# Recurrence: the next turn's operands, pairs and flips set between the state steps, low-rank products into levels 1 and 2

## The chip, the cores and the metric

The kernel runs on one core of a Trainium2 chip. Its engines are TensorE (PE in the profile, its weight loads PEld), VectorE (DVE), ScalarE (ACT), GpSimd (POOL) and SyncE (SP), which here only issues transfers. The metric is the device time of one execution in microseconds, lower is better.

## The reference, cut to what matters

A decoder layer over 1024 positions of width 1024. The change concerns one of its four token mixers, RWKV-7 time mixing with four heads of 64:

```python
def step(S, inp):
    r_t, w_t, k_t, v_t, kk_t, a_t = inp
    sa = jnp.einsum('bhij,bhj->bhi', S, -kk_t)
    S = (S * w_t[:, :, None, :] + sa[..., :, None] * (kk_t * a_t)[:, :, None, :]
         + v_t[..., :, None] * k_t[..., None, :])
    return S, jnp.einsum('bhij,bhj->bhi', S, r_t)
```

The decay w and the rate a come from low-rank products, `tanh(wd) @ w2` and `ad @ a2`, the output gate g from `sigmoid(gd) @ g2`; kk is the normalised key. Behind the scan each head's output is normalised, scaled, given a bonus and gated. Projections, attention and a mixture of experts stand before and after it.

## The kernel before

The recurrence runs in four turns (`TURNS`, m = 0 to 3) of 256 positions, each of four chunks of 64. A turn does, for its eight (chunk pair, head) blocks at once:

1. Operands on VectorE (`operands`, lines 1977 to 1988): `Bt`, `KR[0]`, `KR[1]`, `Kt`, `rk` and the chunk decays `pend`; the last is the semaphore `w_ops`.
2. Pairs on TensorE (`pairs`): 16 products of 64x128 of `Bt` with `KR`, and the same of `Kt`. VectorE masks them into `ab` (`w_ab`) and `ak`. `flip_in` turns `Bt`, `Kt` and `KR[0]` by transposes; ScalarE copies them out (`w_tka`). `centred` makes v without its mean, ScalarE copies it to `vt_`.
3. Five levels that invert a triangular block matrix by doubling. In a level TensorE multiplies `bl` by `xx`, VectorE subtracts from the identity into `t1` (line 2023), TensorE multiplies `xT` and `t1`, ScalarE copies `xx` and `xT` back. GpSimd makes `bl` (line 678). Level 1 starts from the first factor `xT` (line 2014), turned by 16 identity products.
4. The transition: `uz`, then products that VectorE adds up to `G` and `re_` (lines 2040, 2042; `w_re`), then products of `bt`, `uz`, `kt`, `vt_` that wait for both.
5. Four state steps, one a chunk: TensorE multiplies `G` by the state, ScalarE scales it into the next state (`w_S`), and TensorE makes the chunk's output, which ScalarE copies to `yb` (`w_y`).

Work of other turns lies beside that. In turn m the levels hold the output norm of turn m - 1 (sums in level 1, `turn_flip` in level 3, `turn_back` in level 4; then VectorE's `finished`, lines 1992 to 1998) and the preparation of turn m + 1: rates and decays (`rates`, `log_decays`, `decays`), and the key norm (`turn_sums` in level 4, `turn_flip` and `turn_back` behind level 5). Between the state steps stand the low-rank products `loras` of turn m + 2.

Every engine takes its instructions in the written order and waits with semaphores; nothing reorders them. The eight banks of the accumulation memory are shared by hand, so a product can wait for a copy that empties its bank. All matmuls have line 792 (the helper `mm`), all transposes by the identity line 1085, all ScalarE operations line 1434. The names REG_P, REG_W, REG_Y and REG_S in the profile are memory regions that hold many of these tensors; REG_S holds the states and `G`. One fp32 product shows as two matmuls and two weight loads, a transpose as one of each.

## Time and profile before

| what | value |
|---|---|
| timed runs, median (lowest to highest) | 873.74 us (872.42 to 874.85) |
| the profiled execution's span | 873.2 us |
| TensorE busy | 815.8 us, 93% |
| VectorE, ScalarE, GpSimd busy | 460.3, 240.4, 278.8 us |
| the four turns, by pairs of turn m to pairs of turn m + 1 | 36.2, 34.3, 33.5 us, the last 33.8 to its end |
| TensorE's granted clock in the turns | 1.00 of full speed |

The recurrence takes some 138 us of the span, from 340 to 478. The chain that ended last stays on TensorE through most of what comes later. No data transfer of size runs in turns 1 to 3 (the transfer engines are busy 2% there). In the timeline a row is a run of equal instructions: its start, the time from the first one's start to the last one's end, engine and line, operation, out<-in, shape, count, and in brackets the engine's idle time before it with what ended it.

### The profile page before, as it was taken

Reading aid. Unit: us, or ns where it says so; the run is one execution under the profiler, and the core shown is the slowest. Engines: PE = TensorE matmul, PEld = TensorE weight load, DVE = VectorE, ACT = ScalarE, POOL = GpSimd, SP = SyncE. Lnnn points to the kernel's source line nnn. Section 1 sums busy time; section 2 is a strip of 40 time slices with the busy share of each in tenths; the row PEclk is TensorE's granted clock in tenths of the full one; section 3 lists DMA queues with packets and bytes.
Section 4 is the critical chain, followed back from the end, with each engine's and each line's share of the span. In section 5 each row is a group of like instructions: output and inputs, shape, how many; then the busy total and the mean of one; then the engine's idle time right before and its main releaser. Section 6 shows DMA issues by size and latency. Waiting matters only on the chain. (4 is left out here: it accounts for less than half of the span.)

```text
span 873.2 us, 17369 instructions
## 1 busy us (share of the span) xinstructions
PE 815.8 (93%) x7175; PEld 544.7 (62%) x7175; DVE 460.3 (53%) x1154; ACT 240.4 (28%) x581; POOL 278.8 (32%) x267
## 2 busy tenths in 40 slices
PE   8999999999999999799888999999999999999950
PEld 8557544544444355777777455555788888888830
DVE  3750478887830136467664244434645555454534
ACT  6220111112200143455543112221233223232214
POOL 5810000000499501452741100000135565543332
PEclk9999999999999999999999999999999999999995
DMA  9934433445111123000000881112889989888639
GB/s 315 324 90 135 145 120 121 139 158 172 37 38 36 27 70 133 18 3 4 4 4 20 308 325 48 49 73 96 325 296 301 303 285 273 277 267 261 206 73 367
DMA packets 79719, 136.35 MB, mean 156 GB/s; under 512 B 17213, under 2 KB 51226, under 8 KB 79642
## 3 DMA queue, kind: packets, MB, share of 16 engines
q1 hardware_dynamic: 69338, 118.44, 39.0%
q0 software_dynamic: 10304, 16.82, 8.2%
q8 instruction: 57, 0.93, 0.5%
q14 instruction: 20, 0.16, 0.1%
HBM read 124.18 MB, written 29.92 MB: 176 GB/s over the span
## 5 line engine op out<-in xcount | busy, mean ns | idle before, releaser
L792 PE MATMUL banks<-REG_W 128*128 128x512 f32 (+2 forms) x832 | 274.6, 499 | 0.9 <-DVE pend L1988 0.5
L792 PEld LDWEIGHTS banks<-REG_W 128*128 128x128 f32 (+1 forms) x832 | 125.9, 182 | 135.3 <-issue 133.8
L792 PE MATMUL banks<-REG_W,REG_Y 128*128 128x512 f32 x256 | 118.3, 599 | 1.4 <-DVE REG_Y L2236 1.1
L1434 ACT ACTIVATE REG_P<-banks 128x256 f32<-128x256 f32 (+2 forms) x126 | 53.5, 463 | 156.8 <-PE banks L792 137.7
L792 PE MATMUL banks<-REG_P 64*64 64x64 f32 (+3 forms) x2752 | 79.5, 230 | 13.1 <-issue 8.9
L792 PEld LDWEIGHTS banks<-REG_P 64*64 64x64 f32 (+1 forms) x2752 | 67.6, 135 | 23.0 <-issue 16.4
L1434 ACT ACTIVATE REG_Y<-banks,mod,s 128x128 f32<-128x128 f32 x136 | 51.2, 457 | 85.8 <-PE banks L1386 85.8
L792 PEld LDWEIGHTS banks<-REG_W,REG_Y 128*128 128x128 f32 x256 | 45.6, 191 | 44.3 <-issue 44.2
L792 PEld LDWEIGHTS banks<-REG_Y,REG_P 128*128 128x128 f32 (+1 forms) x616 | 63.1, 181 | 7.0 <-issue 7.0
L792 PE MATMUL banks<-REG_Y,REG_P 128*128 128x128 f32 (+1 forms) x616 | 66.6, 276 | 0.1
L636 POOL TENSOR_TENSOR REG_P<-REG_P 128x1040 f32<-128x1040 f32 x2 | 4.8, 2390 | 175.8 <-DVE REG_P L1801 175.8
L792 PE MATMUL banks<-REG_Y,REG_W 128*128 128x128 f32 x512 | 59.9, 275 | 0.2 <-DVE REG_Y L2105 0.2
L792 PEld LDWEIGHTS banks<-REG_Y,REG_W 128*128 128x128 f32 x512 | 58.4, 192 | 1.1 <-DMA REG_W<-in_moe_w_down 1.1
L1715 DVE SCALAR_TENSOR_TENSOR REG_Y<-REG_P,cc,REG_Y 128x256 f32<-128x256 f32 x112 | 54.3, 485 | 4.0
L729 POOL DMA_INDIRECT y_d<-REG_Y,tbl x22 | 34.9, 1589 | 60.0 <-DVE REG_Y L2244 60.0
L678 POOL TENSOR_TENSOR REG_P<-REG_P,lmask 128x512 f32<-128x512 f32 x20 | 26.3, 1322 | 79.7 <-DVE REG_P L2014 79.7
L792 PE MATMUL banks<-REG_P,REG_Y 128*128 128x512 f32 x112 | 51.4, 592 | 0.0
L2105 DVE TENSOR_SCALAR REG_Y<-banks,s,mod 128x128 f32<-128x128 f32 x136 | 46.2, 403 | 2.0 <-PE banks L1386 2.0
L579 POOL TENSOR_SCALAR ss<-ss 128x1 f32<-128x1 f32 x16 | 3.6, 224 | 135.9 <-ACT REG_P L1434 127.8
L2233 DVE SCALAR_TENSOR_TENSOR REG_Y<-REG_Y,banks 128x128 f32<-128x128 f32 x33 | 9.5, 288 | 70.8 <-ACT REG_Y L1434 70.8
L2244 DVE SCALAR_TENSOR_TENSOR REG_Y<-banks,tbl,gtb 128x512 f32<-128x512 f32 x46 | 32.4, 746 | 19.2 <-PE banks L792 19.2
L1434 ACT ACTIVATE REG_Y<-banks 128x128 f32<-128x128 f32 (+2 forms) x43 | 14.8, 345 | 88.4 <-PE banks L792 76.5
(295 smaller groups left out, 1108.1 us busy)
## 6 DMA issues: line engine op xcount, KB each, us to landing
REG_P<-in_w_ada SPq DMA_DIRECT2D x20, 1024.0 KB, 6.2
REG_W<-in_w_in SPq DMA_DIRECT2D x17, 512.0 KB
REG_P<-in_moe_w_gate SPq DMA_DIRECT2D x17, 512.0 KB, 8.3
REG_W<-in_moe_w_gate SPq DMA_DIRECT2D x16, 512.0 KB, 6.4
REG_W<-in_moe_w_up SPq DMA_DIRECT2D x16, 512.0 KB, 10.7
REG_W<-in_moe_w_down SPq DMA_DIRECT2D x16, 512.0 KB, 16.7
REG_P<-in_moe_w_up SPq DMA_DIRECT2D x14, 512.0 KB, 14.9
REG_P<-in_moe_w_down SPq DMA_DIRECT2D x12, 512.0 KB, 21.2
```

What stands on the lines that cost most here:

```text
L579: ch.step(gp.tensor_scalar(sj, sj, EPS, None, ALU.add))
L636: ch.step(gp.tensor_tensor(zc, zc, yc, ALU.mult))
L678: gp.tensor_tensor(bl[:, l % 2], ab[:, :, 0, :], lmask[:, l:l + 1, :].to_broadcast([P, 8, CH]), ALU.mult)\
L729: gp.indirect_dma_start(out=y_d[:, :], out_offset=bass.IndirectOffsetOnAxis(ap=at, axis=0), in_=yo[b], in_offset=None, bounds_check=last_r ...
L792: return pe.matmul(o_, l, r, start=start, stop=stop, skip_group_check=True)
L1434: return act.activation(o_, i_, f, **kw)
L1715: last = stt(dst, src[:, k], cc[:, k:k + 1], dst, ALU.mult, ALU.add)
L2105: last = ts(dst[:, k, :], PS[bank][:, (k - 4) * P:(k - 3) * P], s2[:, k:k + 1], mod[:, M_SH2 + k:M_SH2 + k + 1], ALU.mult, ALU.add)
L2233: ch.step(stt(a1[:, par, :], th[:, par, :], 1.0, PS[2 + par][:, 0:P], ALU.add, ALU.mult))
L2244: last = stt(yo[b][:, h * 512:(h + 1) * 512], PS[4 + 2 * par + h][:, :], gate(TURN[e] if isinstance(e, int) else e), gtb[:, 1, h * 512:(h ...
```

## The change

- VectorE. `operands` is split. `key_operands` (`Bt`, `KR[0]`, `Kt`) runs before the sums `G` and `re_`, behind key work that moved into level 4; `row_operands` (`KR[1]`, `pend`) and `row_keys` (`rk`) run behind `re_`. The masks and the first factor of turn m + 1 (`entered`) close turn m. Scaling the raw keys and scaling the normalised outputs go to ScalarE, so `finished` becomes `unit_rows` in level 4 and `gated_rows` behind level 5; the latter waits for ScalarE (`w_aff`).
- ScalarE. `rates` is done in two parts, behind the identity products' copies and behind level 1; `out_gate` behind level 3; `decays` and the new `scaled_rows` behind level 4, ahead of level 5's copies; `keys_scaled` behind `squash`; the copies of turned operands (`turned`) between the last state copies.
- TensorE. Pairs of `Bt` of turn m + 1 behind step 2, two flips behind step 3, pairs of `Kt`, the third flip and `centred` behind step 4, in banks 4 to 7. `loras` parts 0 and 1 in front of level 1, parts 2 and 3 in level 2, a turn later than before. The key norm is turned in level 5 and its back product stands ahead of `uz`.

GpSimd's and SP's instructions keep their order. The diff, cut:

```diff
+            def transitions(m):
+                pe.wait_ge(s["w_ops"], m + 1)
+                if m > 0:
+                    pe.wait_ge(s["w_bon"], m)
+                    pe.wait_ge(s["w_gg"], m + 1)
+                pairs(Bt, m, "w_abp", (4, 5) if m > 0 else (0, 1))
+
+            def entered(m):
+                pe.wait_ge(s["w_ab"], 2 * m + 2)
+                pairs(Kt, m, "w_akp", (4, 5))
+                pe.wait_ge(s["w_tka"], 3 * m + 1)
+                flip_in(6, lambda p, tk: KR[:, p, 0, tk], 0)
+                pe.wait_ge(s["w_tka"], 3 * m + 2)
+                centred(m, 7)
...
+                if tail and more:
+                    for part in range(2):
+                        loras(m + 1, part)
 
                 for l in range(1, 6):
...
+                    if tail and more and l == 2:
+                        for part in range(2, 4):
+                            loras(m + 1, part)
...
+                    if more and l == 5:
...
+                        turn_flip(front_norm(m + 1))
...
+                if more:
+                    turn_back(front_norm(m + 1))
                 wait("w_w1", 1, 1)
...
-                wait("w_G", 2, 2)
                 wait("w_re", 2, 2)
...
-                        elif m + 2 < TURNS:
-                            loras(m + 2, 2 * n + c)
-                        elif more:
-                            centred(m + 1, 4, range(2 * n + c, 2 * n + c + 1))
-                        else:
+                        elif more and (n, c) == (0, 1):
+                            transitions(m + 1)
+                        elif more and (n, c) == (1, 0):
+                            flip_in(6, lambda p, tk: Bt[:, p, tk], 0)
+                            flip_in(7, lambda p, tk: Kt[:, p, tk], 0)
+                        elif not more:
                             beside(1, 4)
-                if m + 2 < TURNS:
-                    centred(m + 1, 4)
+                if more:
+                    entered(m + 1)
...
+            def scaled_rows(m):
+                act.wait_ge(s["w_nbu"], tail_norm(m))
+                for p in range(2):
+                    last = fn(yb[:, p], yb[:, p], ACT.Identity, scale=pc[:, R_LNG + p:R_LNG + p + 1],
+                              bias=pc[:, R_LNB + p:R_LNB + p + 1])
+                last.then_inc(s["w_aff"], 1)
...
+                    if l == 1 and more:
+                        rates(m + 1, (1,))
...
+                    if l == 3 and tail and more:
+                        out_gate(m + 1)
+                    if l == 4 and more:
+                        decays(m + 1)
+                    if l == 4 and tail:
+                        scaled_rows(m - 1)
...
-                if more:
-                    decays(m + 1)
                 if m + 2 < TURNS:
                     squash(m + 2)
+                    act.wait_ge(s["w_re"], 2 * m + 1)
+                    keys_scaled(m + 2)
...
+            def unit_rows(m):
+                tt(by_half(yb), by_half(yb), back(tail_norm(m)), ALU.mult).then_inc(s["w_nbu"], 1)
+
+            def gated_rows(m):
+                dve.wait_ge(s["w_aff"], m + 1)
+                ch.step(tt(yb, yb, bon[:, m % 2], ALU.add))
+                tt(yT[:, 6:8, m * W2:(m + 1) * W2], yb, gate_rows(m), ALU.mult).then_inc(s["w_yT"], 1)
...
-                if more:
-                    keys_scaled(m + 1)
                 for l in range(1, 6):
...
+                    if tail and l == 4:
+                        unit_rows(m - 1)
                     if more and l == 4:
                         key_norm(m + 1)
-                if tail:
-                    finished(m - 1)
+                        wait("w_tok", 3, 3)
+                        keys(m + 1)
+                        keys_finished(m + 1)
                 if more:
                     norm_turned(front_norm(m + 1))
-                    keys(m + 1)
+                if tail:
+                    gated_rows(m - 1)
+                if more:
+                    normed_keys(m + 1)
+                    key_operands(m + 1)
                 for c in range(2):
                     wait("w_rgp", 2, c + 1)
...
                 if more:
-                    normed_keys(m + 1)
+                    row_operands(m + 1)
...
                 if more:
-                    keys_finished(m + 1)
-                    operands(m + 1)
+                    entered(m + 1)
```

TensorE, end of turn 1, before: the third and the fourth state step (products on REG_S), the low-rank products behind each (lor), then `centred` (cen), the pairs of `Bt` (REG_W 64x128), three flips, the pairs of `Kt`.

```order
L792 MATMUL banks<-REG_S 64x64 x4
L792 MATMUL banks<-REG_P,REG_S 64x64 x4
L792 MATMUL banks<-lt,lor 128x256
L792 MATMUL banks<-REG_S 64x64 x4
L792 MATMUL banks<-REG_P,REG_S 64x64 x4
L792 MATMUL banks<-lt,lor 128x256
L792 MATMUL banks<-cen,REG_P 128x128 x4
L792 MATMUL banks<-REG_W 64x128 x16
L1085 MATMUL banks<-ident,REG_W 128x128 x4
L1085 MATMUL banks<-ident,REG_P 128x128 x4
L1085 MATMUL banks<-ident,REG_W 128x128 x4
L792 MATMUL banks<-REG_W,REG_P 64x128 x16
```

The same place in after, from the second state step on.

```order
L792 MATMUL banks<-REG_S 64x64 x4
L792 MATMUL banks<-REG_P,REG_S 64x64 x4
L792 MATMUL banks<-REG_W 64x128 x16
L792 MATMUL banks<-REG_S 64x64 x4
L792 MATMUL banks<-REG_P,REG_S 64x64 x4
L1090 MATMUL banks<-ident,REG_W 128x128 x4
L1090 MATMUL banks<-ident,REG_P 128x128 x4
L792 MATMUL banks<-REG_S 64x64 x4
L792 MATMUL banks<-REG_P,REG_S 64x64 x4
L792 MATMUL banks<-REG_W,REG_P 64x128 x16
L1090 MATMUL banks<-ident,REG_W 128x128 x4
L792 MATMUL banks<-cen,REG_P 128x128 x4
```

The pairs of `Bt` and two flips moved ahead of the last steps, the low-rank products left this place.

ScalarE, level 4 of turn 1 to the end of `uz`, before, with the semaphores that a row waits for: copies of `xx` (w_x2p) and `xT` (w_x2t), `uz`, and the exponentials of `decays` (w_L).

```order
L1434 ACTIVATE REG_P<-banks 128x256 [waits w_x2p] x2
L1434 ACTIVATE REG_P<-banks 128x256 [waits w_x2t] x4
L1434 ACTIVATE REG_P<-banks 128x512 [waits w_uzp] x2
L1434 ACTIVATE REG_W<-REG_W 128x512 [waits w_L]
L1434 ACTIVATE REG_W<-REG_W 128x512 x2
```

After:

```order
L1463 ACTIVATE REG_P<-banks 128x256 [waits w_x2p] x2
L1463 ACTIVATE REG_P<-banks 128x256 [waits w_x2t] x2
L1463 ACTIVATE REG_W<-REG_W 128x512 [waits w_L]
L1463 ACTIVATE REG_W<-REG_W 128x512 x2
L1463 ACTIVATE REG_W<-REG_W,pc 128x256 [waits w_nbu]
L1463 ACTIVATE REG_W<-REG_W,pc 128x256
L1463 ACTIVATE REG_P<-banks 128x256 [waits w_x2t] x2
L1463 ACTIVATE REG_P<-banks 128x512 [waits w_uzp] x2
```

Five passes stand between level 4's and level 5's copies of `xT`, which were neighbours.

VectorE, turn 1, behind level 5, before: `finished` (L1992 to L1998), the turned key norm, two key scalings, then `G` (L2040).

```order
L1992 TENSOR_TENSOR REG_W<-REG_W,banks 128x512 [waits w_nrb]
L1995 TENSOR_SCALAR REG_W<-REG_W,pc 128x256 [waits w_nbu]
L1995 TENSOR_SCALAR REG_W<-REG_W,pc 128x256
L1997 TENSOR_TENSOR REG_W<-REG_W,REG_P 128x512 [waits chain_dve]
L1998 TENSOR_TENSOR REG_Y<-REG_W,REG_Y 128x2x256 [waits chain_dve]
L1937 COPY nrT<-banks 128x128 [waits w_nrt]
L1966 TENSOR_SCALAR REG_P<-REG_W,hp 128x256 [waits w_tha]
L1966 TENSOR_SCALAR REG_P<-REG_W,hp 128x256
L2040 TENSOR_TENSOR REG_S<-banks,identq 128x2x128 [waits w_rgp]
```

After: the key norm, `gated_rows` (L2066, L2067), normalised keys (L2031), key operands (L2036 to L2039), `G` (L2119).

```order
L1993 COPY nrT<-banks 128x128 [waits w_nrt]
L2066 TENSOR_TENSOR REG_W<-REG_W,REG_P 128x512 [waits w_aff]
L2067 TENSOR_TENSOR REG_Y<-REG_W,REG_Y 128x2x256 [waits chain_dve]
L2031 TENSOR_TENSOR REG_W<-REG_W,banks 128x512 [waits w_nrb]
L2036 TENSOR_TENSOR REG_W<-REG_W 128x512 [waits w_exp,w_nbu]
L2037 TENSOR_TENSOR REG_W<-REG_W 128x512 [waits chain_dve]
L2038 TENSOR_TENSOR REG_W<-REG_W 128x2x256
L2039 TENSOR_TENSOR REG_P<-REG_P,REG_W 128x512
L2119 TENSOR_TENSOR REG_S<-banks,identq 128x2x128 [waits w_rgp]
```

The normalised keys and three key operands, which stood behind `re_`, now stand ahead of `G`; the output's own norm and scaling left this place.

## Rows read from the trace of the kernel before

**Rows 1.** The page: its head, and the queue of instruction transfers (packets, MB, share).

```profile
span 873.2 us, 17369 instructions
...
q8 instruction: 57, 0.93, 0.5%
```

**Rows 2.** Timeline, TensorE: first state steps, one second step, first products of level 1.

```profile
370.40 0.45 PE L792 MATMUL banks<-REG_S 64*64 64x64 f32 x8
...
381.80 1.09 PE L792 MATMUL banks<-REG_P 64*64 64x64 f32 x30
...
404.27 0.45 PE L792 MATMUL banks<-REG_S 64*64 64x64 f32 x8
...
416.10 1.09 PE L792 MATMUL banks<-REG_P 64*64 64x64 f32 x30
...
439.40 0.45 PE L792 MATMUL banks<-REG_S 64*64 64x64 f32 x8
...
440.47 0.45 PE L792 MATMUL banks<-REG_S 64*64 64x64 f32 x8
...
449.58 1.09 PE L792 MATMUL banks<-REG_P 64*64 64x64 f32 x30
```

**Rows 3.** Timeline, the crossing from turn 1 to turn 2.

```profile
407.69 0.52 ACT L1434 ACTIVATE REG_S<-banks,pend 128x64 f32<-128x64 f32 x2 [0.72 <-PE banks L792]
...
409.66 1.16 PE L792 MATMUL banks<-cen,REG_P 128*128 128x128 f32 x8
...
410.75 1.10 PE L792 MATMUL banks<-REG_W 64*64 64x128 f32 x32
...
411.79 0.66 PE L1085 MATMUL banks<-ident,REG_W 128*128 128x128 f32 x4
...
414.70 1.28 PE L792 MATMUL banks<-identq,REG_P 64*64 64x64 f32 x32 [0.35 <-DVE REG_P L2014]
```

**Rows 4.** Timeline, low-rank products between the state steps of turn 1.

```profile
406.56 0.48 PE L792 MATMUL banks<-lt,lor 32*128 32x256 f32 x1
...
406.56 0.48 PE L792 MATMUL banks<-REG_P,lor 32*128 32x256 f32 x1
...
407.80 0.70 PE L792 MATMUL banks<-lt,lor 64*128 64x256 f32 x2
```

**Rows 5.** Timeline, TensorE in levels 2 and 3 of turn 2.

```profile
421.45 2.18 PE L792 MATMUL banks<-REG_P 64*64 64x64 f32 x87 [0.69 <-issue]
...
425.48 1.79 PE L792 MATMUL banks<-REG_P 64*64 64x64 f32 x60 [0.68 <-issue]
```

**Rows 6.** Timeline, from level 4's copies on, turn 1 and (last row) turn 2.

```profile
394.42 1.40 ACT L1434 ACTIVATE REG_P<-banks 128x256 f32<-128x256 f32 x4 [2.83 <-PE banks L792]
...
400.06 1.66 ACT L1434 ACTIVATE REG_W<-REG_W 128x512 f32<-128x512 f32 x3
...
401.44 0.42 DVE L2040 TENSOR_TENSOR REG_S<-banks,identq 128x256 f32<-128x256 f32 x1 [0.43 <-PE banks L792]
...
402.44 0.41 DVE L2042 TENSOR_TENSOR REG_P<-banks,REG_W 128x256 f32<-128x256 f32 x1
402.47 0.91 ACT L1434 ACTIVATE REG_W<-REG_P,pc 128x256 f32<-128x256 f32 x2
...
405.47 0.69 DVE L1981 TENSOR_TENSOR REG_W<-REG_W 128x512 f32<-128x512 f32 x1
...
406.20 0.69 DVE L1982 TENSOR_TENSOR REG_W<-REG_W 128x512 f32<-128x512 f32 x1
...
406.81 0.68 DVE L1983 TENSOR_TENSOR REG_W<-REG_W 128x512 f32<-128x512 f32 x1
...
429.80 1.40 ACT L1434 ACTIVATE REG_P<-banks 128x256 f32<-128x256 f32 x4 [2.54 <-PE banks L792]
```

**Rows 7.** Timeline, VectorE and GpSimd in front of level 1 (turn 1; last row turn 3).

```profile
380.43 2.55 POOL L678 TENSOR_TENSOR REG_P<-REG_P,lmask 128x512 f32<-128x512 f32 x2 [17.43 <-DVE REG_P L2014]
...
381.46 1.66 DVE L1913 TENSOR_SCALAR REG_W<-REG_P,pc 128x256 f32<-128x256 f32 x2
...
450.30 0.89 DVE L2023 TENSOR_TENSOR REG_P<-identq,banks 128x256 f32<-128x256 f32 x2 [0.97 <-PE banks L792]
```

More of the change, by code:

```diff
@@ L1008, in loras @@
                         mm(PS[6][:, at], lor[0:32, wide], lt[0:32, :])
-                        mm(PS[7][:, at], lor[32:64, wide], pT[32:64, B_LORA, PAD + m * W2:PAD + (m + 1) * W2])
+                        last = mm(PS[7][:, at], lor[32:64, wide], pT[32:64, B_LORA, PAD + m * W2:PAD + (m + 1) * W2])
+                        if p == 1:
+                            last.then_inc(s["w_lwa"], 1)
                 for p in range(2):
@@ L1145, in turn @@
                 wait("w_x1", 1, 1)
-                wait("w_ab", 2, 2)
-                blocks(1, 0, xT, lambda i, r: identq[r, :], "w_xp")
-                wait("w_ak", 2, 1)
-                blocks(4, 1, xT, lambda i, r: identq[r, :], "w_xp")
+                if tail:
+                    pe.wait_ge(s["w_S"], 4 * m)
+                else:
+                    wait("w_ab", 2, 2)
+                blocks(2 if tail else 1, 0, xT, lambda i, r: identq[r, :], "w_xp")
+                if not tail:
+                    wait("w_ak", 2, 1)
+                blocks(3 if tail else 4, 1, xT, lambda i, r: identq[r, :], "w_xp")
+                if tail and more:
+                    for part in range(2):
+                        loras(m + 1, part)
                 for l in range(1, 6):
@@ L1158, in turn @@
                         wait("w_bl", 5, l)
-                        if l == 1:
+                        if l == 1 and tail:
+                            pe.wait_ge(s["w_y"], 2 * m)
+                        elif l == 1:
                             wait("w_ak", 2, 2)
@@ L1173, in turn @@
                         if tail:
+                            wait("w_ak", 2, 2)
                             turn_sums(tail_norm(m - 1), sqt, tail_squares(m - 1))
@@ L1537, in squash, with rates @@
                 last.then_inc(s["w_sq"], 1)
-            def rates(m):
+            def rates(m, parts=range(2)):
                 if m > 0:
                     act.wait_ge(s["w_ops"], m)
-                for i, (dst, done) in enumerate(((lw, "w_th"), (aa, "w_tha"))):
-                    act.wait_ge(s["w_lora"], m + 1)
+                for i in parts:
+                    dst, done = ((lw, "w_th"), (aa, "w_tha"))[i]
+                    act.wait_ge(s["w_lwa"], m + 1)
                     for p in range(2):
@@ L1574, in turn @@
                     squares(m - 1)
-                for i, (dst, bank) in enumerate(((bt, 2), (kt.rearrange("p n (h d) -> p (n h) d", d=HD), 3), (wk[:, :, 1, :], 5))):
-                    wait("w_tok", 3, i + 1)
-                    fn(dst, PS[bank].rearrange("p (i d) -> p i d", d=HD)).then_inc(s["w_tka"], 1)
                 if not tail:
+                    for i, bank in enumerate((2, 3, 5)):
+                        turned(0, i, bank)
                     centred(0, 2)
-                for n, bank in enumerate((1, 4)):
+                for n, bank in enumerate((2, 3) if tail else (1, 4)):
                     wait("w_xp", 2, n + 1)
@@ L1583, in turn @@
                 if more:
-                    rates(m + 1)
+                    rates(m + 1, (0,))
+                if more and not tail:
+                    keys_scaled(1)
                 for l in range(1, 6):
@@ L2016, in turn, with wait @@
                     wait("w_akp", 2, q + 1)
-                    masked(ak, q, (4, 0)[q]).then_inc(s["w_ak"], 1)
-                if more:
-                    keys_scaled(m + 1)
+                    masked(ak, q, ((4, 5) if m > 0 else (4, 0))[q]).then_inc(s["w_ak"], 1)
+            def turn(m):
+                def wait(name, per, k):
+                    dve.wait_ge(s[name], m * per + k)
+                more, tail = m + 1 < TURNS, m > 0
                 for l in range(1, 6):
@@ L2063, in _ @@
             projected(17, 1)
-            operands(0)
+            key_operands(0)
+            row_operands(0)
+            row_keys(0)
             v1, v_mu = pT[:, B_V + 1, PAD:PAD + T], pc[:, R_MU + B_V + 1:R_MU + B_V + 2]
```

96 lines of the change are left out of this document (53 added, 43 removed).

## The prediction

> **What bounds the kernel now.** I read the page first: one execution of 873.2 us [rows 1]. The median of the timed runs, 873.74, lies 0.5 above that, so a change of the span is carried to the median as it stands. Then the timeline of the recurrence. A turn has two halves. From the first state step to level 1 of the next turn, which I call the crossing, few products run and engines wait for one another; the marks are the first product on REG_S of a turn and the first products of level 1 [rows 2]. The crossings take 381.80 - 370.40 = 11.4, 416.10 - 404.27 = 11.8 and 449.58 - 439.40 = 10.2 us. In the other half, levels 1 to 5 and the products behind them, TensorE runs nearly without pause; where it pauses the releaser is "issue", nothing the profile shows [rows 5]. Two such restarts, 421.45 and 425.48, lie 4.0 us apart. The reader is to see that a crossing is full of waits that work could fill, and that the levels are not. What follows the recurrence waits for its end and moves with it.
>
> **The crossing, worked for the changed order.** T0 is the first state step. Without a filler that is late, steps follow every 440.47 - 439.40 = 1.07 [rows 2]: product, ScalarE's copy of the state (0.52 for its two [rows 3]), product. Step 2 stands at 1.07. Its own products take about 0.6, then the pairs of Bt: they stood 411.79 - 410.75 = 1.04 ahead of the flips [rows 3], so step 3 starts at 2.7. The two flips behind it, some 0.5 each by the 0.66 of the first with its drain [rows 3], put step 4 at 4.3. The pairs of Kt run from 4.9 to 5.95, the third flip to 6.4. Then centred, which waits until ScalarE has emptied bank 7: state copy from 4.8, the y copy, one copy of 128x512 (0.6; three exponentials of that size take 1.66 [rows 6]), done about 6.1, so that it doesn't wait. It takes 410.75 - 409.66 = 1.09 [rows 3], and the identity products start at 7.5. Their other condition, the first transition factor from VectorE, came 414.70 - 410.75 = 3.95 after the start of the Bt pairs, and VectorE was the releaser [rows 3]; now that is 1.7 + 3.95 = 5.6, hidden. Level 1 followed 416.10 - 414.70 = 1.4 later [rows 2, 3]. That gives 8.9, plus 0.4 because ScalarE now squares y (a 128x512 pass, 0.6 likewise) between the copy of v and the copy that level 1 waits for: 9.3 for the crossing 2 to 3, 0.9 less than before.
>
> The crossings 0 to 1 and 1 to 2 also get four of the low-rank passes in front of level 1. A pass of 256 columns starts 0.35 behind another (0.70 for two [rows 4]); those of 32 rows run two at a time on different partitions, so parts 0 and 1 take four slots, 1.3 to 1.4, of which the 0.4 just named is hidden: 9.9 to 10.0. Against 11.4 and 11.8 this is 1.5 and 1.9 less. **Crossings together: -4.3.** Bounds: -6.3 if the passes hide wholly behind ScalarE's copies, -1.2 if bank 7 or the late copies cost one more 1.07 step in each.
>
> **Level 2.** The other low-rank passes, four slots of 0.35 with all partitions, stand between the level's first products and its second. VectorE's subtraction covers little of that. Turn 1: +1.4. In turn 2 the pause of 0.69 "issue" before 421.45 falls into this level [rows 5] and should take up half or more, since such a pause is paid once by whatever is late: +0.5. On the other side VectorE no longer scales the keys before level 1. Its two passes ran from 381.46 for 1.66, to 383.1, while in turn 3, without them, the subtraction came 450.30 - 449.58 = 0.72 after the level's start [rows 2, 7]; in turn 1 that would be 382.5. So 0.6 is offered to three turns. I take none of it, since the next 4.0 us between two instruction pauses absorb it. **Together +1.9**, bounds 0 and +2.8 (both turns in full, no relief); with all of the relief kept, 1.8 less.
>
> **From level 4 to the first state step.** This is where the change costs. A is the end of ScalarE's four copies of level 4: 394.42 + 1.40 = 395.8 in turn 1, 429.80 + 1.40 = 431.2 in turn 2 [rows 6]. T0 came 8.45 and 8.2 after it [rows 2, 6]. Now ScalarE first takes the three exponentials, 1.66, and the two scaled rows of 128x256, for which the 0.91 of two such passes stands [rows 6]: free at A + 2.6. Level 5's copies, which followed at once, wait for that; through the products of uz and the gate the first sums G could be had at about A + 6.5.
>
> VectorE waits longer. Its gated_rows waits for the scaled rows, and behind it in its queue stand the normalised keys, the key operands and then G. From A + 2.65: two gated passes and the key pass, 0.7 each, to A + 4.7; the first key operand 406.20 - 405.47 = 0.73, since the next reads it, then three at 406.81 - 406.20 = 0.61 [rows 6]: G at A + 7.3. The four sums G and re took 402.44 + 0.41 - 401.44 = 1.41, and T0 came 404.27 - 402.85 = 1.42 behind them [rows 2, 6]. T0 = A + 10.1. **Turn 1: +1.65, turn 2: +1.9.** Turn 0 has no rows of an earlier turn to finish, so 0.9 + 1.4 fall away and its chain, A + 7.8, is shorter than turn 1's was: 0. Turn 3 prepares no operands: 0. Together +3.55; bounds +1.6 (only ScalarE's lateness counts) and +5.6 (level 5 late too, by the key work put in front of it).
>
> **Taken at nothing:** the row operands, bonus and row keys behind re, 0.6 to 0.7 each as the passes in [rows 6], so pend stands about 1.0 after re, before T0, and the bonus 0.3 after T0; the Bt pairs ask for both only at T0 + 1.7. If they were late by more than 1.4, steps 3 and 4 would shift by the rest. Turning the key norms (one flip, one back product) is moved from behind level 5 to beside its subtractions; these are 12 short products that TensorE ran anyway. GpSimd's queue and SP's keep their rows.
>
> **Sum:** -4.3 + 1.9 + 3.55 = +1.2: span 874.4, median 875.0. The work moved out of the crossing reappears in front of the state steps, where VectorE and ScalarE now are late.
>
> **What the skill says here.** The pauses in [rows 5] come with the instruction queue's 57 packets and 0.93 MB, 16 KB each [rows 1]. The Trainium skill, "Runtime: NRT & Kernel Launch", section "Instruction fetch mechanics", says fetching in 16 KiB blocks is mostly hidden since dispatch is slower than the refill. The trace disagrees, if these pauses are that refill. By the page the 0.6 would be kept in three turns and turn 2 would pay 1.4: the sum would be +0.3.
>
> **Rivals.**
> Faster: ScalarE's and VectorE's lateness in level 5 falls into instruction pauses that TensorE has there anyway, and the low-rank passes hide in them too. Crossings -4.3, level 2 +0.5, T0 half of +1.6: -3.0, median 870.7. For it: the pauses exist in every turn [rows 5]. Against: VectorE's chain to G is one dependent queue, and a TensorE pause doesn't shorten it.
>
> Slower: the key work in front of level 5 (two scalings, one 128x512 product, one 128x512 scaling) runs beside GpSimd's power and its products, and is slowed as the key scaling in front of level 1 was: 1.66 for two 128x256 passes beside GpSimd's products of 380.43 to 382.98 [rows 7], where ScalarE needs 0.91 for the like [rows 6]. With the product, 0.69 by its like [rows 6], and the last scaling, 0.4 to 0.7 (an estimate from these rows), that is 2.8 to 3.0, against 1.9 to 2.2 undisturbed; level 5's subtractions wait behind it, and A keeps its place while everything behind level 5 moves. It decides from the point where level 5's products are done before the key work is. Some 0.4 of that work stands behind the products already; with 0.9 more it is 1.3 in each of three turns on top of the sum: +5.1, median 878.8. The Trainium skill, "GPSIMD Engine Reference", section "1. Specifications", has GpSimd's SBUF interfaces shared with VectorE, in contention with its instructions in a 2-port mode or with two SBUF inputs. The 1.66 agrees in direction, and by the page the product with its two inputs would suffer as well.
>
> It doesn't do what it says: the operands come too late for the steps (pend or bonus), and the pairs still stand behind them. The crossings save nothing: +4.3 more, +5.5, median 879.2.
>
> **How the numbers follow.** Forecast, 873 to 877.5: 0.55. Faster rival: 0.17. Slower rival: 0.2. Late operands: 0.08. A measurement can tell about 0.3%, 2.6 us, so faster is below 871.1, slower above 876.4. Nearly all of the faster rival counts as faster, with a little left within; of the forecast about a fifth lies above 876.4. Faster 0.17, same 0.5, slower 0.33. The range leaves out the ends of both: 870.5 to 879. The likeliest case's own range, 873 to 877.5, holds most of both "same" and a part of "slower".
>
> **What would show it.** In the trace of after: crossings of 10, 10 and 9.3; the Bt pairs behind step 2 with no wait for VectorE; a pause of TensorE before its products of bt and uz, released by re; VectorE idle ahead of gated_rows, released by ScalarE; level 2 longer by the passes. Wrong if T0 stays 8.2 to 8.5 behind A, if level 2 is no longer than it was, or if level 5's subtractions come late.

## The result

The changed kernel took 866.96 us (median of 4 runs, 865.31 to 868.61) beside 873.08 (871.72 to 874.85) of the kernel before: ratio 0.9926, 95% interval 0.9902 to 0.9949. The same program, timed again beside other runs of the kernel before, took 867.85 beside 873.40, ratio 0.9940 (0.9922 to 0.9957). It is faster by 0.6 to 0.7%. Forecast were 875.0 and a range from 870.5 to 879, with 0.17 for faster. **The prediction missed on the side that it held least likely.**

The page of after, its head and the queue of instruction transfers (packets, MB, share), against [rows 1]:

```profile
span 866.8 us, 17377 instructions
...
q8 instruction: 57, 0.93, 0.4%
```

The span fell by 873.2 - 866.8 = 6.4, the median by 6.1. Where it went is read from the same marks as [rows 2]. Timeline of after, TensorE: the first products of level 1 (REG_P) and the first state steps (REG_S), in order of time:

```profile
345.90 0.80 PE L792 MATMUL banks<-REG_P 64*64 64x64 f32 x20
...
369.52 0.39 PE L792 MATMUL banks<-REG_S 64*64 64x64 f32 x6
...
378.68 1.09 PE L792 MATMUL banks<-REG_P 64*64 64x64 f32 x30
...
402.99 0.45 PE L792 MATMUL banks<-REG_S 64*64 64x64 f32 x8
...
412.14 0.56 PE L792 MATMUL banks<-REG_P 64*64 64x64 f32 x12
...
436.53 0.38 PE L792 MATMUL banks<-REG_S 64*64 64x64 f32 x5
...
445.09 0.39 PE L792 MATMUL banks<-REG_P 64*64 64x64 f32 x6 [0.40 <-ACT REG_P L1463]
...
466.40 0.27 PE L792 MATMUL banks<-REG_S 64*64 64x64 f32 x2
```

The crossings are 378.68 - 369.52 = 9.16, 9.15 and 8.56 instead of 11.40, 11.83 and 10.18: **-6.55**. The stretches from level 1 to the first state step, which I call the levels, are 23.62, 24.31, 24.39 and 21.31. Before, level 1 of turn 0 began at 346.12 and turn 3's first step at 472.37; with the marks of [rows 2] the levels were 24.28, 22.47, 23.30 and 22.79. Their sum went from 92.84 to 93.63: **+0.8**, where +5.45 had been forecast. The start moved by -0.22 and what follows the recurrence by -0.43. Together that is -6.4.

So the crossings gave 2.2 more than forecast, and the levels took 4.6 less. The second is the larger question.

Timeline of after, TensorE in the crossing from turn 1 to turn 2, against [rows 3]:

```profile
404.06 0.45 PE L792 MATMUL banks<-REG_S 64*64 64x64 f32 x8 [0.39 <-ACT REG_S L1463]
...
404.57 1.04 PE L792 MATMUL banks<-REG_W 64*64 64x128 f32 x30
405.45 0.40 PE L792 MATMUL banks<-REG_S 64*64 64x64 f32 x8
...
406.01 0.66 PE L1090 MATMUL banks<-ident,REG_W 128*128 128x128 f32 x4
...
407.03 0.45 PE L792 MATMUL banks<-REG_S 64*64 64x64 f32 x8
...
407.55 1.04 PE L792 MATMUL banks<-REG_W,REG_P 64*64 64x128 f32 x30
...
410.00 1.15 PE L792 MATMUL banks<-identq,REG_P 64*64 64x64 f32 x32
```

The pairs of Bt (404.57) and the flips (406.01) stand between the steps, no wait for VectorE in front of them. The identity products start 410.00 - 402.99 = 7.0 behind the first step.

Timeline of after, turn 1 from level 4's copies to the products in front of the state steps, against [rows 6]; three engines, put together:

```profile
391.70 1.40 ACT L1463 ACTIVATE REG_P<-banks 128x256 f32<-128x256 f32 x4 [1.98 <-PE banks L792]
392.98 1.68 ACT L1463 ACTIVATE REG_W<-REG_W 128x512 f32<-128x512 f32 x3
394.54 1.09 ACT L1463 ACTIVATE REG_W<-REG_W,pc 128x256 f32<-128x256 f32 x2
...
395.66 0.69 DVE L2066 TENSOR_TENSOR REG_W<-REG_W,REG_P 128x512 f32<-128x512 f32 x1 [1.61 <-ACT REG_W L1463]
...
400.25 0.41 DVE L2119 TENSOR_TENSOR REG_S<-banks,identq 128x256 f32<-128x256 f32 x1
...
401.71 1.16 PE L792 MATMUL banks<-REG_P 64*64 64x64 f32 x64 [0.98 <-DVE REG_P L2121]
```

This is the lateness that the prediction described, row for row: VectorE's gated rows wait 1.61 for ScalarE, the sums G start at 400.25, and TensorE waits 0.98 for re. With A, the end of level 4's copies on ScalarE, at 391.70 + 1.40 = 393.10 the first state step stands at A + 9.89; 10.1 was forecast, 8.45 was before. In turn 2 it is again 9.89 (A = 426.64), 8.2 before.

Timeline of after, TensorE in levels 1 and 2 of turn 1 (the norm's sums of squares, the products behind them, the low-rank passes, the products behind those):

```profile
379.63 0.60 PE L792 MATMUL banks<-ones,REG_W 64*64 64x1 f32 x29
380.05 1.18 PE L792 MATMUL banks<-REG_P 64*64 64x64 f32 x63
...
383.18 1.13 PE L792 MATMUL banks<-lt,lor 64*128 64x256 f32 x4
384.24 2.31 PE L792 MATMUL banks<-REG_P 64*64 64x64 f32 x96
```

The passes hold TensorE for 384.24 - 383.18 = 1.06, 1.4 was forecast. And yet the levels as a whole hardly grew: up to A, turn 1 got 0.40 longer (14.02 to 14.42) and turn 2 got 0.60 shorter (15.10 to 14.50).

### The profile page after: what moved, and what is told of

The parts are those of the page before. It is cut to its first block, busy times and chain, and to the rows that moved or that the text cites. A ratio compares the mean times of both kernels' runs of the same rounds, so it can differ in the third digit from the quotient of the medians.

```text
span 866.8 us, 17377 instructions
## 1 busy us (share of the span) xinstructions
PE 810.2 (93%) x7175; PEld 542.8 (63%) x7175; DVE 455.4 (53%) x1142; ACT 245.0 (28%) x593; POOL 278.4 (32%) x267
## 4 chain that ended last, share of the span: by engine, by line
PE 76%; DVE 10%; DMA 5%; issue 3%; ACT 3%; SPq 1%; POOL 1%; DVEq 0%; POOLq 0%; ACTq 0%
PE banks L792 71%; PE banks L1415 3%; DVE REG_Y L1771 3%; DMA REG_P<-in_w_ada 1%; ACT REG_W L1463 1%; ACT REG_P L1463 1%; DVE REG_P L2364 1%; DMA xn_d<-REG_P 1%; DMA REG_P<-y_d 1%; PE banks L1346 1%; DVE REG_W L1878 1%; DMA REG_Y<-xn_d,tbl 1%; DVE mx L1881 1%; PE banks L1090 1%; DMA y_d<-REG_Y,idx 1%
```

## The experiments

**Theory.** The gain is the filled crossing. The levels are held by the supply of TensorE's instructions (in the profile, pauses with releaser "issue"), so that work added there fills pauses that TensorE has anyway. Counted over the records of TensorE's stream, in which one of these small products is 4 entries (two weight loads, two products), the long pauses with releaser "issue" fall on every 256th entry, and follow one another in after by 3.7 to 4.15 us. From level 1 to the first state step of turn 1 stand 1611 entries before and 1620 after. **Rivals:** the levels are paid by work, and something else gave it back (VectorE freed of the key scaling; the places on which the 256th entries happen to fall); or the operands made earlier, not the order of TensorE, shortened the crossings.

In the table the levels and crossings are read from marks as above, and "median" is beside that of the kernel before on the same chip. The four kernels with products ahead of the recurrence follow in the text. In turn 0 of a_both, a_sums and a_ph128 TensorE's granted clock stood at its lower level of 1.2 GHz for 3.4 us, in that of a_work2 for 6.9, so turn 0 of these is not to be compared.

| kernel | crossings | levels, turns 0 to 3 | sum of levels | median / before |
|---|---|---|---|---|
| before | 11.40, 11.83, 10.18 | 24.28, 22.47, 23.30, 22.79 | 92.8 | |
| after | 9.16, 9.15, 8.56 | 23.62, 24.31, 24.39, 21.31 | 93.6 | 866.96 / 873.08 |
| a_again (after once more) | 9.15, 9.15, 8.56 | 23.55, 24.64, 24.09, 21.86 | 94.1 | 867.85 / 873.40 |
| a_late (fill behind step 4) | 10.82, 10.82, 10.23 | 23.40, 24.55, 24.75, 21.31 | 94.0 | 874.07 / 873.11 |
| b_keys (key scaling alone) | 11.40, 11.83, 10.18 | 24.26, 22.95, 22.10, 22.80 | 92.1 | 873.06 / 873.58 |
| a_lora1 (low-rank passes of 1 column) | 8.62, 8.63, 8.56 | 23.61, 24.00, 24.62, 21.58 | 93.8 | one run, 867.58 |
| a_both (lateness away) | 9.15, 9.15, 8.56 | 24.08, 23.77, 22.96, 21.58 | 92.4 | 867.42 / 873.11 |
| a_sums (fewer entries) | 9.15, 9.15, 8.56 | 23.97, 24.69, 24.50, 22.89 | 96.1 | 870.10 / 873.11 |
| a_work (+12 entries a turn) | 9.15, 9.15, 8.56 | 24.54, 25.23, 24.80, 22.19 | 96.8 | 871.87 / 873.40 |
| a_work2 (+16 entries) | 9.15, 9.15, 8.56 | 27.62, 25.62, 25.03, 23.33 | 101.6 | 871.45 / 872.94 |
| a_entries (+256 entries) | 9.15, 9.15, 8.56 | 27.62, 28.69, 28.52, 26.35 | 111.2 | 887.11 / 873.40 |
| a_entries2 (+256 entries) | 9.15, 9.15, 8.56 | 27.24, 28.14, 27.24, 25.28 | 107.9 | 882.30 / 872.94 |

**The fill undone (a_late).**

```
                         elif more and (n, c) == (0, 1):
-                            transitions(m + 1)
-                        elif more and (n, c) == (1, 0):
-                            flip_in(6, lambda p, tk: Bt[:, p, tk], 0)
-                            flip_in(7, lambda p, tk: Kt[:, p, tk], 0)
...
                 if more:
+                    transitions(m + 1)
+                    flip_in(6, lambda p, tk: Bt[:, p, tk], 0)
+                    flip_in(7, lambda p, tk: Kt[:, p, tk], 0)
                     entered(m + 1)
```

In the part of the edit that is left out here, ScalarE's copies of these two flips move behind the state copies as well.

> The changed kernel with one part undone: the pairs of Bt and the two flips of Bt and Kt stand behind state step 4 again instead of between the steps; everything else of the change stays. Theory (the filled steps are the gain): steps 1.07 us apart, step 4 at 3.2, pairs at 3.9, VectorE's two masks behind them, Kt's pairs at 6.2, identity products at 8.9, level 1 at about 11.0 us behind the first state step instead of 9.15, 9.15 and 8.55; 1.8 each, together 5 to 6 us, median 872 to 873. Rival (what shortened the crossing is that the operands are made earlier, the order on TensorE matters little): crossings longer by 0.6 each or less, median at most 869.

Timeline of a_late, TensorE, the crossing from turn 1 to turn 2:

```profile
403.91 0.45 PE L792 MATMUL banks<-REG_S 64*64 64x64 f32 x8
...
404.98 0.45 PE L792 MATMUL banks<-REG_S 64*64 64x64 f32 x8 [0.39 <-ACT REG_S L1461]
...
406.05 0.45 PE L792 MATMUL banks<-REG_S 64*64 64x64 f32 x8 [0.39 <-ACT REG_S L1461]
...
407.12 0.45 PE L792 MATMUL banks<-REG_S 64*64 64x64 f32 x8 [0.39 <-ACT REG_S L1461]
...
407.63 1.04 PE L792 MATMUL banks<-REG_W 64*64 64x128 f32 x30
...
410.08 1.10 PE L792 MATMUL banks<-REG_W,REG_P 64*64 64x128 f32 x32 [0.39 <-DVE REG_P L2072]
...
412.60 1.15 PE L792 MATMUL banks<-identq,REG_P 64*64 64x64 f32 x32
```

Three waits of 0.39 stand between the steps, and the identity products start 8.7 behind the first. The crossings are 1.67 each longer, the time 874.07: ratio to before 1.0009 (0.9992 to 1.0026). With everything else of the change kept, the gain is gone: **the filled steps are the gain**, and earlier operands without them are worth nothing that can be measured. Of the 6.55 that the crossings got shorter, the order of the steps is 5.0. The other 1.5 is there in a_late too, in the first two crossings, whose gaps held low-rank passes before [rows 4]; but with its levels 1.2 longer than before it doesn't show in the time.

**The key scaling alone (b_keys).** The kernel before; the two scalings leave VectorE and stand on ScalarE behind level 3's copies.

```
-                if more:
-                    keys_scaled(m + 1)
...
+                    if l == 3 and more:
+                        keys_scaled(m + 1)
```

> The kernel before with one part of the change alone: the scaling of the next turn's keys goes from VectorE ahead of level 1 to ScalarE behind its level 3 copies, where ScalarE idles some 2 us. Theory that VectorE's relief is part of the gain: VectorE's first subtraction of level 1 stands 0.72 us behind the level's start instead of 1.25 in turns 0 to 2, and level 1 to first state step gets 0.3 to 0.6 shorter in each of them: -1 to -1.7 us together, median 871.4 to 872.1. Rival (the next pause for instructions takes it back, as the prediction had it): the subtraction is earlier, and the stretches keep their length within 0.2 us, median 872.6 to 873.4.

Timeline of b_keys, VectorE's first subtraction of turn 1:

```profile
380.81 0.89 DVE L2027 TENSOR_TENSOR REG_P<-identq,banks 128x256 f32<-128x256 f32 x2 [0.97 <-PE banks L792]
```

It stands 380.81 - 380.09 = 0.72 behind the level's start, as both theories had it. Ratio 0.9997 (0.9983 to 1.0012): no gain that can be measured; in the trace turn 2 is 1.2 shorter and turn 1 is 0.5 longer. The prediction's "I take none of it" holds.

**The low-rank passes priced (a_lora1).** They write one column instead of 256 in turns 1 and 2; the rest of their results is left out.

> The changed kernel with the eight low-rank passes of turns 1 and 2 cut to one column each, so that their results are left out; the number of instructions stays. It prices the passes. The prediction's rule (a slot is paid on the path): level 1 to first state step shorter by about 1.0 us in turns 1 and 2 (24.32 and 24.39 now), crossings into turns 1 and 2 shorter by 0.6 (9.15, like the last one's 8.55). Theory that the levels are held by the supply of TensorE's instructions, 256 of them every 3.6 to 4.1 us: crossings shorter by 0.6, but the two stretches from level 1 to the first state step by less than 0.4, since the next pause grows by what the passes gave back.

Timeline of a_lora1, TensorE, level 2 of turn 1:

```profile
383.00 0.60 PE L792 MATMUL banks<-lt,lor 64*128 64x1 f32 x4
383.53 2.31 PE L792 MATMUL banks<-REG_P 64*64 64x64 f32 x96
```

The passes give back 1.06 - 0.53 in each place. In the crossings this is kept in full: 8.62 and 8.63 instead of 9.15. In the levels it is not: turn 1 -0.31, turn 2 +0.23, while two profiles of the unchanged program differ by 0.3 there (after, a_again). In turn 2 the pauses with releaser "issue" grew together from 1.3 to 2.1. The one timed run, 867.58, is too few to tell 1 us.

**Where the 256th entries fall (b_ph64, b_ph128, b_ph192, a_ph128).** 32, 64 or 96 small products ahead of the recurrence; nothing else changes.

```
+            for _ in range(32):
+                mm(PS[1][0:CH, 0:CH], ident[0:CH, 0:CH], ident[0:CH, 0:CH])
```

> The kernel before with 32 small products (64x64, some 1.04 us by the like rows) put into TensorE's stream ahead of the recurrence, so that every later instruction stands 64 places further on. Nothing in the recurrence changes. Counted in the trace, TensorE's pauses with releaser 'issue' fall on every 256th instruction of its stream, and the instruction queue's 16 KB packets start about 1.1 to 1.4 us behind each of them. Theory of instruction supply: the pauses move to other products, and a stretch from level 1 to the first state step, 24.28, 22.47, 23.30 and 22.79 us in turns 0 to 3, changes by 0.3 to 1.5 us in single turns, in either direction; turn 3 above all, whose 1.63 us pause inside level 2 to 3 goes or shrinks when the 256th place no longer falls into the identity products. The crossings change less, under 0.5. Rival (the pauses have other reasons, or are covered by the engines' waits anyway): all four stretches keep their length within 0.15 us, and the span is longer by the 1 us of the products or less.

> As with 64 places, but 64 products and 128 places, half of a 256 period. Instruction supply: the pauses stand 128 places earlier in the program than in the kernel before; single stretches from level 1 to the first state step differ from 24.28, 22.47, 23.30 and 22.79 by 0.3 to 1.5 us, and turn 3 comes out nearer to the 21.32 of the changed kernel. Rival: all stretches as before within 0.15 us, span longer by up to 2 us for the products.

> As with 64 places, but 96 products and 192 places. Instruction supply: again other stretches, single turns by 0.3 to 1.5 us; the four cases together (0, 64, 128, 192 places) show how far the recurrence, 126.25 us from level 1 of turn 0 to the first state step of turn 3, hangs on where the 256th instructions fall: a spread of 1 to 3 us. Rival: a spread under 0.3 us.

> The changed kernel with 32 small products ahead of the recurrence, 128 entries, half a period (in the kernel before 32 products moved the pauses by 128 places, where 64 had been counted). If the gain of the change hung on where the 256th entries happen to fall, the recurrence from level 1 of turn 0 to the first state step of turn 3 would come back from 120.5 towards 123 to 126 us. If it is the crossings, these stay 9.15, 9.15 and 8.55 within 0.4 each, single stretches of the levels change by up to 1.5 in either direction, and the recurrence stays within 119.5 to 121.8. The time itself is longer by the 3 us or so of the products.

The entries had been miscounted: the traces show 4 to a product, so that the shifts were 128, 256 and 384 places, and b_ph128 is the kernel before with a whole period, a control. It repeats the kernel before (levels 23.75, 22.75, 23.25, 22.50; the crossings the same to 0.01). Half a period moves single levels in b_ph64 and b_ph192 alike: turn 3 to 21.80 and 22.15 instead of 22.79, turn 2 to 24.68 and 24.09 instead of 23.30. The sums of the levels stay 93.1, 92.3 and 92.4. The crossings of b_ph64 and b_ph192 are 11.39, 11.40 and 9.97, together 0.65 shorter than before. In a_ph128 the levels are 23.95, 25.00, 24.88 and 21.62, and the crossings 9.15, 9.15 and 8.56. Its recurrence, from level 1 of turn 0 to the first step of turn 3, took 122.3 (120.5 in after). That is past the 119.5 to 121.8 expected if the crossings are the gain, and short of the 123 to 126 expected if the place of the pauses is. The four profiled runs took 877.98, 883.26, 882.75 and 874.63, mostly since the products ahead delay level 1 of turn 0 (to 348.5, 353.8 and 356.2 in the first three, 349.9 in the last). So the place of the pauses decides which turn is long, up to 1.4 us; it doesn't make the 6.5 of the crossings. It does decide a part of what is kept of them: crossings and the levels of turns 1 to 3 together gain 4.5 to 5.1 in the change as it stands (after and a_again beside before), and 3.4 to 3.9 half a period further on (a_ph128 beside b_ph64 and b_ph192). These are single profiles.

Turn 3, where the change adds nothing to the levels, shows one such shift. Timeline of before, TensorE in levels 2 and 3 of turn 3, then the like rows of after:

```profile
455.87 1.34 PE L792 MATMUL banks<-REG_P 64*64 64x64 f32 x41 [1.42 <-issue]
```

```profile
450.27 1.62 PE L792 MATMUL banks<-REG_P 64*64 64x64 f32 x49 [0.30 <-issue]
```

1.1 of the 1.5 that turn 3 got shorter is this pause. The instruction queue's packet nearest to level 1 started 0.2 before it in the kernel before and 1.2 before it in after. Turn 3 is short in a_again and a_ph128 too (21.86, 21.62).

**The lateness taken away (a_both).**

```
-                    if l == 4 and more:
+                    if l == 3 and more:
                         decays(m + 1)
...
-                if tail:
+                if tail and not more:
                     gated_rows(m - 1)
...
                     row_keys(m + 1)
+                if tail and more:
+                    gated_rows(m - 1)
```

> The changed kernel with its lateness between level 4 and the first state step taken away: ScalarE's three exponentials stand behind its level 3 copies, where it idles 1.98 us, instead of behind level 4's; VectorE finishes the earlier turn's rows (two 128x512 passes) behind the next turn's row keys instead of ahead of the key operands. Theory of the prediction's term (the first state step is late because VectorE makes the sums G and re late, 0.98 us of TensorE's wait in turn 1): G at about 399.4 instead of 400.25, the first state step 0.8 to 1.2 us earlier in turns 1 and 2 and 0 to 0.5 in turn 0, together -1.6 to -2.9, median 864 to 865.4. Rival (the supply of instructions holds the end of the levels anyway): stretches within 0.3 us, median 866.4 to 867.4.

Timeline of a_both, turn 1: ScalarE, VectorE, TensorE:

```profile
390.44 1.69 ACT L1463 ACTIVATE REG_W<-REG_W 128x512 f32<-128x512 f32 x3
392.56 1.40 ACT L1463 ACTIVATE REG_P<-banks 128x256 f32<-128x256 f32 x4 [0.43 <-PE banks L792]
...
396.81 0.69 DVE L2031 TENSOR_TENSOR REG_W<-REG_W,banks 128x512 f32<-128x512 f32 x1 [1.90 <-PE banks L792]
...
400.24 0.42 DVE L2119 TENSOR_TENSOR REG_S<-banks,identq 128x256 f32<-128x256 f32 x1
...
401.71 1.16 PE L792 MATMUL banks<-REG_P 64*64 64x64 f32 x64 [0.59 <-DVE REG_P L2121]
```

From A, 392.56 + 1.40 = 393.96, to the first step it is 9.03 instead of 9.89. VectorE now waits 1.90 for TensorE, whose turned key norm (ahead of L2031) comes out of level 5: that is the next late thing. The levels sum to 92.4, 1.2 less than after's (1.7 less in turns 1 to 3); in time nothing of it is seen (867.42, ratio 0.9929, 0.9908 to 0.9950). That interval reaches 1.8 us to either side, so a gain of this size is neither shown nor excluded.

**The supply itself.** Four kernels add products to level 3 of every turn of the changed kernel. a_work and a_work2 add 3 and 4 wide products, 12 and 16 entries; a_entries and a_entries2 add 64 small ones, 256 entries. a_entries wrote one column a product, in part over 16 columns of the output gate's bank that are still wanted, so that the gate's values there are lost; a_entries2 and a_work2 write only into free parts of banks.

a_entries2:

```
+                    if l == 3:
+                        pe.wait_ge(s["w_tha"], min(m + 2, TURNS))
+                        for i in range(16):
+                            for h, c in corners:
+                                mm(PS[4 + 3 * h][cr(c), 320:384], ident[hb(h), CH * h:CH * h + CH], ident[hb(h), CH * h:CH * h + CH])
```

a_work2:

```
+                    if l == 3:
+                        pe.wait_ge(s["w_tha"], min(m + 2, TURNS))
+                        for i in range(4):
+                            mm(PS[4][:, 0:W2], ident[CH:P, :], pT[CH:P, B_R, PAD:PAD + W2])
```

> The changed kernel with work added and hardly any entry of TensorE's stream: three products of 64 rows and 256 columns into a free bank in level 3 of every turn, 12 entries, about 1.6 us of TensorE by the low-rank rows (two took 1.06). Theory that the levels are held by the supply of TensorE's entries, 256 every 3.6 to 4.1 us: the next pause shrinks by what was added, a stretch from level 1 to the first state step grows by 0 to 0.5, four together by under 2 us, median 867 to 869. Rival (TensorE's work is paid in the levels, as the prediction had it): 1.3 to 1.6 a turn, together 5 to 6.5, median 872 to 873.5.

> The counterpart: in the same place 64 products of 64 rows and one column in every turn. They are 256 entries, just one period, so that what follows in a turn meets the same places; their work on TensorE is 4 times that of the 32 rows of a norm's sums, which took 0.42, so 1.7 us, like that of the kernel with three wide products. Theory of supply: one period more in every turn, 3.6 to 4.1 us, together 14 to 16.5, median 881 to 883.5. Rival (work is what is paid): the same 1.3 to 1.7 a turn as the wide products, together 5 to 7, median 872 to 874.

> The counterpart: four products of 64 rows and 256 columns in the same place, 16 entries, 2.1 us of TensorE by the low-rank rows (two in 1.06). Three of them grew a stretch from level 1 to the first state step by 0.4 to 0.9. Theory of supply: the fourth adds most of its 0.53, since the next pause has been used up: 1.0 to 1.5 a turn, together 4 to 6, median 872 to 874, a third of what the 256 entries cost. Rival (work is paid alike): the same growth as with the 256 entries within 0.5 us a turn.

> The changed kernel with 64 products of the levels' own size (64x64) into free parts of two banks in level 3 of every turn: 256 entries of TensorE's stream, one period, 2.1 to 2.9 us of TensorE by the rows of the levels (64 rows in 1.04 to 1.16, 96 in 2.31). Theory of supply: one period of 3.6 to 4.1 us more in every turn, less what of it VectorE's subtraction covers: 3.3 to 4.1 a turn, together 13 to 16.5, median 881 to 884. Rival (work is paid, less what lies behind VectorE and ScalarE): as much as four wide products of the same time in the same place, 1.2 to 2.1 a turn, together 5 to 8.5, median 873 to 876.

Stretches of a_entries, a_entries2 and a_work2 (us; busy time and count of PE, PEld, DVE, ACT, POOL; then TensorE's granted clock, DMA share, GB/s):

```profile
345.00:485.00 140.00, 123.37 (x4179) 112.02 (x4173) 77.33 (x157) 68.78 (x183) 57.94 (x42) 0.90 0.05 18
```

```profile
345.00:485.00 140.00, 117.32 (x4221) 104.39 (x4217) 76.55 (x165) 69.93 (x188) 56.08 (x42) 1.00 0.05 16
```

```profile
345.00:380.00 35.00, 30.43 (x918) 26.95 (x918) 20.75 (x40) 18.93 (x51) 14.19 (x11) 0.90 0.17 63
380.00:415.00 35.00, 31.50 (x996) 27.47 (x995) 22.24 (x46) 20.73 (x55) 15.74 (x12) 1.00 0.02 4
```

In a_entries the clock was 0.90 (some 6.9 us of every turn at the lower level of 1.2 GHz), so its +4.4 a turn are not the entries' alone. In a_entries2 it was 1.00 throughout; in a_work2 from turn 1 on. Turns 1 to 3 of these two compare. Timelines of TensorE in level 3 of turn 1, a_entries2 first:

```profile
389.63 2.19 PE L792 MATMUL banks<-ident 64*64 64x64 f32 x120
...
393.74 2.01 PE L792 MATMUL banks<-REG_P 64*64 64x64 f32 x82 [1.62 <-issue]
```

```profile
391.43 1.99 PE L792 MATMUL banks<-REG_P,ident 64*128 64x256 f32 x8
393.35 0.34 PE L792 MATMUL banks<-identq,nrp 64*64 64x64 f32 x8
```

Both additions hold TensorE for about 2 us. The 256 entries make the levels longer by 3.83, 2.85 and 3.97, the 16 entries by 1.31, 0.64 and 2.02 (against after): 3.55 and 1.3 a turn. In medians it is 882.30 against 871.45. Three wide products, 1.6 us, cost 0.74 (a_work). There neither expectation held: all four levels grew by 3.1, where the supply theory had under 2 and paid work 5 to 6.5, and the median of 871.87 lies just under the range for paid work. So the supply holds the levels in part.

The pauses themselves say what was covered. Added up over the levels of turns 1 to 3 (brackets of 0.15 and more with releaser "issue"), they are 6.0 in before, 4.3 in after and 4.8 in a_again. They fall to 0.7 when a_work adds 4.8 of work, are 3.6 in a_work2, grow to 5.3 when a_lora1 takes 1.06 of work away, and to 10.1 with the entries of a_entries2. **In the levels work in many entries costs more than it takes TensorE, work in few entries half to two thirds.** The Trainium skill, "Runtime: NRT & Kernel Launch", section "Instruction fetch mechanics", has the fetching mostly hidden; a_entries2 disagrees, with a pause of 1.62 behind the added products.

**Fewer entries (a_sums).** The sums of squares by 4 products of 128 rows instead of 16 of 64.

> The changed kernel with the same work in fewer instructions: the sums of squares of the norms inside a turn (three for keys, three for rows) by 4 products of 128 rows and 2 columns instead of 16 of 64 rows and 1 column. Four entries of TensorE's stream to a product, that is 48 fewer in each, while the time on TensorE is about the same (8 such rows took 1.05 us, the 32 small rows about 0.9). Theory of instruction supply (256 entries every 3.6 to 4.1 us in the levels): 48 entries are 0.7 us, six times, less what other waits take: the stretches from level 1 to the first state step together 1.5 to 4 us shorter, median 863 to 865.5. Rival (TensorE's work or the other engines bound the levels): each sum costs 0.1 to 0.3 us more for the change of tile size, median 867 to 869.

Timeline of a_sums, TensorE, level 1 of turn 1:

```profile
380.46 1.05 PE L792 MATMUL banks<-bones,REG_W 128*128 128x2 f32 x8
381.44 1.16 PE L792 MATMUL banks<-REG_P 64*64 64x64 f32 x64
```

It is slower than after: 870.10, ratio to before 0.9957 (0.9942 to 0.9972). The premise was wrong: the wide sums hold TensorE 0.98 where the small ones held it 380.05 - 379.63 = 0.42. Six times 0.56 of work came in for 288 entries saved, and level 1 itself got 0.66 longer in turns 1 to 3. This doesn't speak for the theory. The pauses of all four turns, added up as above, did fall, from 7.9 to 6.1, less than the work that came in.

## Why the prediction was wrong

Forecast were +1.2 for the span, measured -6.4. Of the difference of 7.6, the crossings are 2.25, level 2 in turns 1 and 2 is 2.1, the levels of turns 0 and 3 are 2.1, the lateness is 0.4, and what lies ahead of and behind the recurrence is 0.65.

**Crossings: -4.3 forecast, -6.55 measured.** The mechanism was right (order, covers, no wait for the operands or for bank 7), and the sizes were too large: step 4 at 4.04 instead of 4.3, identity products at 7.0 instead of 7.5, and level 1 in the last crossing 1.55 behind them, where 1.8 had been forecast with ScalarE's squares of y. The 0.6 for the low-rank passes came out (9.15 - 8.56 = 0.59), but by luck: by the prediction's own terms, 9.3 with 1.3 to 1.4 added and 0.4 taken off, the first two crossings come to 10.2 to 10.3 and not to 9.9 to 10.0, which would have made the sum of the crossings some -3.6. The passes took 1.06 and not 1.3 to 1.4. The bound of -6.3 let the passes hide but kept the 0.5 of the steps, and was passed though the passes did not hide.

**Level 2: +1.9 forecast, -0.2 measured up to A** (turn 1 +0.40, turn 2 -0.60). The sign that the prediction set, "level 2 is no longer than it was", is met in turn 2; in turn 1 the level got 0.9 longer (the next flip of the norm came 7.31 behind level 1, now 8.23), and half of that was gone by A. **Level 4 to the first state step: +3.55 forecast, +3.13 measured** (1.44 and 1.69) where the prediction put it, G at A + 7.15 for the 7.3 forecast. This lateness was paid: a_again, a_late, a_lora1 and a_work have the same 9.9 from A to the first step. **Turns 0 and 3: nothing forecast, -0.66 and -1.48 measured**, without any work taken from TensorE there.

**The step that failed**, besides the size of the crossings, is the price of the levels ahead of A. The prediction had the right rule, "such a pause is paid once by whatever is late", and used it to refuse VectorE's 0.6 and to halve turn 2's passes; then it added the passes as work that is paid, and took turns 0 and 3 at nothing. Its own [rows 5] showed two pauses 4.0 apart. A count and a division would have warned: 1611 entries are 6.3 periods, at 3.7 to 4.15 each 23 to 26 us, as long as a turn's levels. The added passes fell into these pauses. The last stretch of a turn is different: there the engines wait for one another, and what is late is paid.

The "faster" rival had half of this and got 0.17: the passes hid, the lateness that it halved did not. It priced the crossings at -4.3 as well and came to 870.7.

The chances don't follow from their parts either: a fifth of 0.55 with 0.2 and 0.08 makes 0.39 for slower, not 0.33. Two roundings are off by 0.1: 873.74 + 1.2 is 874.9, and -4.3 with three steps of 1.07 is -1.1.

**The other rivals.** Key work in front of level 5 slowed by GpSimd: it would have put the first step 1.3 further behind A than the sum did, and 9.89 is less than the 10.1 of the sum. Late operands: the pairs of Bt have no wait. Key scaling at nothing: right (b_keys).

**Open:** why 288 entries saved took only 1.8 us out of the pauses (a_sums), whether the 1.2 us that a_both saves in the trace are there in its time, and how much of turn 0's and turn 3's gain another place of the pauses would leave; single levels differ by up to 0.55 from profile to profile of one program, which hides gains of that size.

## What to carry to other kernels

Before adding up costs in a dense stretch of small products, count its instructions and see how far apart the pauses with releaser "issue" lie. Where count and spacing make up the stretch, work that adds few instructions was paid in part here (next to nothing of the passes' 1.06, half to two thirds of the 1.6 and 2.0 of a_work and a_work2), work with many cost more than its time on TensorE (3.55 for about 2), and freeing another engine gained nothing that could be measured (b_keys). Fill stretches where the engines wait for one another first: the 5.0 of the filled steps were kept whole in the time (a_late). A rule that is used against a gain has to be used against the costs as well.

## What was not expected of the hardware

256 entries of TensorE's stream cost 3.55 us a turn where the products themselves took about 2 (a_entries2). In the traces of before and after the pauses for them come 3.7 to 4.15 us apart, and a packet of the instruction queue took 0.9 to 1.5.

64 one-column products in level 3 brought the granted clock from 1.00 to 0.90 of the stretch (a_entries): in every turn it fell to the lower level for some 6.9 us, in turn 1 from 392.5, while these products ran (390.98 to 393.1). Products of 64 columns in their place did not (a_entries2). The other kernels show at most one such stretch in the recurrence, in turn 0.
